# Moving the second token tile's transposes, merging its low-part products, and computing its norm as a sum of two scaled terms

### What does this kernel compute?

```python
def rms_norm(x, g):
    y = x * lax.rsqrt(jnp.mean(x * x, axis=-1, keepdims=True) + EPS)
    return y * g

# first block, each of two layers (mixer: convolution + latent attention, or conformer convolution)
x = x + rms_norm(mixer(rms_norm(x, g0)), g1)
x = x + rms_norm(jnp.square(jax.nn.relu(rms_norm(x, g2) @ w1)) @ w2, g3)
# second block
x = x + rms_norm(hybrid_mixer(rms_norm(x, attn_pre_norm)), attn_post_norm)
h = rms_norm(x, ffn_pre_norm)
x = x + rms_norm((jax.nn.silu(h @ w_gate) * (h @ w_up)) @ w_down, ffn_post_norm)
```

### What was edited?

In `wide_by_tile` the low-weight pass of the first piece no longer runs for tile 0 alone between the tiles; it runs once for all 256 tokens at the end. At the first projection tile 1's transposes stand between tile 0's two pieces, and at the other three calls they follow tile 0's second piece, with four filler products behind them. In the first norm, the squares, high parts and low parts of the two tiles are interleaved by halves on ScalarE and VectorE. At the boundaries in `SCALE_LATER`, tile 1's next norm is `post_1 * gain * rs_post + x * gain`, where `x * gain` and `post_1 * gain` are formed ahead of `rs_post`, and the residual is updated after it. Furthermore, the bias products of `pw2` stand inside `turn_normed`; in `w_in_2` the low-weight passes of the first two pieces for tile 1 stand right behind their high passes; and the first tall piece there does its low-weight part last. Left out of the diff: in `pw1`, the bias product moves from ahead of the stage to the middle of its first block, and VectorE's low part of that bias moves from the end of the first MLP to the start of `pw1`.

```diff
@@ -300,6 +300,7 @@
         SCALE_LATER = (1, 3)
         junk = AR(0, M, D)
         gain_rows = AR(2048, P, p=KD)
+        post_1, pre_1 = AR(4608, D), AR(5632, D)
         gain_col = st[:, 176:176 + KD]
         ss = st[:, 0:2]
         rstd = st[:, 2:4]
...
@@ -809,6 +810,27 @@
                         dve.wait_ge(S("ssq"), ssqs[0] + h + 1)
                         link(gain_half(1, h))
 
+                def gain_half_1(h):
+
+                    g = norms[0]
+                    dve.wait_ge(S("ssq"), ssqs[0] + h + 1)
+                    link(tt(post_1[:, half[h]], tall_out(ACC, 1)[:, half[h]], gain[g % 4][:, half[h]], ALU.mult))
+
+                def pre_half_1(h):
+
+                    link(tt(nrm[:, 1, half[h]], post_1[:, half[h]], gain[(norms[0] + 1) % 4][:, half[h]], ALU.mult))
+
+                def add_pre_1(g):
+
+                    next_rstd()
+                    ssqs[0] += 4
+                    for h in half:
+                        stt(nrm[:, 1, h], nrm[:, 1, h], rs_post[:, 1:2], pre_1[:, h], ALU.mult, ALU.add)\
+                            .then_inc(S("normed"), 1)
+                    for h in half:
+                        stt(x[:, 1, h], post_1[:, h], rs_post[:, 1:2], x[:, 1, h], ALU.mult, ALU.add)\
+                            .then_inc(S("x_new"), 1)
+
                 def post_add(m):
 
                     next_rstd()
...
@@ -856,15 +878,20 @@
                     post_gain(0)
                     if s in SCALE_LATER:
                         post_add_pre(s, 0, g + 1)
+                        link(tt(pre_1, x[:, 1, :], gain[(g + 1) % 4][:, :], ALU.mult))
+                        gain_half_1(0)
                     else:
                         post_add(0)
                         pre_tile(0, g + 1)
-                    post_gain(1, 0)
+                        post_gain(1, 0)
                     low_tile(0, TURN_BANK[s])
-                    post_gain(1, 1)
                     if s in SCALE_LATER:
-                        post_add_pre(s, 1, g + 1)
+                        pre_half_1(0)
+                        gain_half_1(1)
+                        pre_half_1(1)
+                        add_pre_1(g + 1)
                     else:
+                        post_gain(1, 1)
                         post_add(1)
                         lo_half(last + 2, 0)
                         pre_tile(1, g + 1)
...
@@ -900,16 +927,15 @@
                     for h in half:
                         tsc(nrm[:, m, h], x[:, m, h], rs_pre[:, m:m + 1], None, ALU.mult).then_inc(S("normed"), 1)
 
-                def first_low(m):
-
-                    for k0 in range(0, KD, TILE_STEP[m]):
-                        his[0] += 1
-                        dve.wait_ge(S("act_hi"), his[0])
-                        for k in range(k0, k0 + TILE_STEP[m]):
-                            ins = stt(act_hl[:, k, T + m * P:T + (m + 1) * P], turned_part(ACC, m, k, 1)[:, 0, :],
-                                      gain_col[:, k:k + 1], act_hl[:, k, m * P:(m + 1) * P].bitcast(F32),
-                                      ALU.mult, ALU.subtract)
-                        ins.then_inc(S("act_lo"), 1)
+                def first_low(m, k0):
+
+                    his[0] += 1
+                    dve.wait_ge(S("act_hi"), his[0])
+                    for k in range(k0, k0 + TILE_STEP[m]):
+                        ins = stt(act_hl[:, k, T + m * P:T + (m + 1) * P], turned_part(ACC, m, k, 1)[:, 0, :],
+                                  gain_col[:, k:k + 1], act_hl[:, k, m * P:(m + 1) * P].bitcast(F32),
+                                  ALU.mult, ALU.subtract)
+                    ins.then_inc(S("act_lo"), 1)
 
                 first_square(0)
                 dve.wait_ge(S("gain_turned"), 1)
...
@@ -917,10 +943,11 @@
                 dve.wait_ge(S("gain_col"), 1)
                 first_norm(0)
                 first_square(1)
-                first_low(0)
+                first_low(0, 0)
                 first_norm(1)
-                lo_until(0)
-                first_low(1)
+                first_low(0, 4)
+                first_low(1, 0)
+                first_low(1, 4)
                 lo_until(1)
                 norms[0] = 1
                 dve.sem_inc(S("gain_used"), 1)
...
@@ -1536,19 +1561,28 @@
                         act_high(turned(bank, 2 * j, 2), 2 * j, 2)
 
 
-                for m in range(M):
+                def first_square(m):
+
                     act.wait_ge(S(f"x_in{m}"), 16)
                     f(junk[:, m, 0:512], x[:, m, 0:512], ACT.Square, scale=1.0 / D ** 0.5, accum_out=ssx[:, 2 * m:2 * m + 1])\
                         .then_inc(S("first_sq"), 1)
+
+                def first_high(m, k0):
+
+                    turns[0] += 1
+                    act.wait_ge(S("turned"), turns[0])
+                    for k in range(k0, k0 + TILE_STEP[m]):
+                        ins = f(act_hl[:, k, m * P:(m + 1) * P], turned_part(ACC, m, k, 1)[:, 0, :], ACT.Copy,
+                                scale=gain_col[:, k:k + 1])
+                    ins.then_inc(S("act_hi"), 1)
+
+                first_square(0)
                 act.wait_ge(S("gain_col"), 1)
-                for m in range(M):
-                    for k0 in range(0, KD, TILE_STEP[m]):
-                        turns[0] += 1
-                        act.wait_ge(S("turned"), turns[0])
-                        for k in range(k0, k0 + TILE_STEP[m]):
-                            ins = f(act_hl[:, k, m * P:(m + 1) * P], turned_part(ACC, m, k, 1)[:, 0, :], ACT.Copy,
-                                    scale=gain_col[:, k:k + 1])
-                        ins.then_inc(S("act_hi"), 1)
+                first_high(0, 0)
+                first_square(1)
+                first_high(0, 4)
+                first_high(1, 0)
+                first_high(1, 4)
 
                 def wide_half(b):
                     piece_done(W_IN_WIDE[b] + 1)
...
@@ -2056,10 +2090,12 @@
                         return ins
 
                     for m in range(M):
-                        if m == 1 and turn_late:
+                        if m == 1 and not turn_between:
                             turn_m(turn_bank, 1)
                             keep_warm(turn_bank, 4)
                         for h in range(2):
+                            if m == 0 and h == 1 and turn_between:
+                                turn_m(turn_bank, 1)
                             pe.wait_ge(S("w_hi"), n + h + 1)
                             wh = pv_hl(w_hi, n + h)
                             for kk in range(4):
...
@@ -2067,17 +2103,12 @@
                                 for c in range(4):
                                     ins = mm(by_tile(ps[:, UP + c, :], m), wh[:, kk, c * P:(c + 1) * P],
                                              by_tile(act_hl[:, 4 * h + kk, :], m), m == 0 and h == 0 and kk == 0, False)
-                        if m == 0:
-
-                            if not turn_late:
-                                turn_m(turn_bank, 1)
-                            arrived(n)
-                            low_part(n, slice(0, P), range(4))
                     if between:
                         between()
+                    arrived(n)
                     arrived(n + 1)
                     for c in range(4):
-                        low_part(n, slice(P, T), (c,))
+                        low_part(n, slice(0, T), (c,))
                         ins = low_part(n + 1, slice(0, T), (c,))
                         if c == 3:
                             ins.then_inc(S("pe_piece"), 2)
...
@@ -2094,6 +2125,9 @@
                                 pe.wait_ge(S("normed"), normed[0] + k // 4 + 1)
                             else:
                                 pe.wait_ge(S("normed_1"), k // 4 + 1)
+                            if m == 1 and k == 4:
+                                for b in range(4):
+                                    mm(ps[:, ACC + b, :], sel[:, b % 2, :], bias_pw2, True, False)
                             if m == 0 and k >= 4:
                                 pe.wait_ge(S("z_odd" if k % 2 else "z"), k // 2 - 1)
                             ins = turn(z_bank(k)[:, m * P:(m + 1) * P], nrm[:, m, k * P:(k + 1) * P])
...
@@ -2118,7 +2152,7 @@
                     pe.wait_ge(S("rows_in"), 16 * 5)
                     turn(ps[:, ACC + 3, 0:VROWS], rows[0:VROWS, 0, :]).then_inc(S("cols"), 1)
 
-                wide_by_tile(W_IN_WIDE[0], ACC, turn_rows, turn_late=False)
+                wide_by_tile(W_IN_WIDE[0], ACC, turn_rows, turn_between=True)
                 lows[0] += TILE_LOWS
                 pe.wait_ge(S("cols_read"), 1)
                 for j, (k, kn) in enumerate(TALL_K):
...
@@ -2238,7 +2272,7 @@
 
                 def mlp(n0, s):
                     blocks = MLP_BLOCKS * s
-                    wide_by_tile(n0, ACC, out=True, turn_late=2 * s + 1 not in SCALE_LATER)
+                    wide_by_tile(n0, ACC, out=True)
                     lows[0] += TILE_LOWS
 
 
...
@@ -2414,11 +2447,12 @@
```

(38 more changed lines are left out.)

### What does the profiler show before the change?

One profiled execution on the slowest core, in us unless ns is written; L12 is line 12 of the kernel. 1 busy time (PEld: TensorE's weight loads), 2 busy tenths in 40 slices (PEclk: granted clock), 3 DMA queues, 4 the chain that ended last, 5 costly groups with the idle time before them and its releaser, 6 DMA issues.

```text
span 922.0 us, 13057 instructions
## 1 busy us (share of the span) xinstructions
PE 901.8 (98%) x4934; PEld 756.7 (82%) x4934; DVE 689.9 (75%) x725; ACT 268.9 (29%) x550; POOL 284.0 (31%) x182
## 2 busy tenths in 40 slices
PE   8999999999999999999999999999999999999997
PEld 6987788888887787688888888888867888888886
DVE  5779879777777775769877777669787687676774
ACT  3537441111112511342111111455586411111112
POOL 5100055444442332136444443200000243333331
PEclk9999999999999999999999999999999999999999
DMA  8851625655558265216655555366502356556641
GB/s 290 283 204 79 219 85 200 226 182 182 182 195 276 99 208 183 92 46 228 201 200 198 200 200 178 107 226 215 219 1 81 104 196 216 190 179 211 192 137 46
DMA packets 82376, 160.29 MB, mean 174 GB/s; under 512 B 5065, under 2 KB 40667, under 8 KB 82337
## 3 DMA queue, kind: packets, MB, share of 16 engines
q1 hardware_dynamic: 82176, 159.68, 50.5%
q10 hardware_dynamic: 160, 0.07, 0.0%
HBM read 158.68 MB, written 1.05 MB: 173 GB/s over the span
## 4 chain that ended last, share of the span: by engine, by line
PE 85%; DVE 8%; ACT 3%; issue 2%; POOL 1%; DMA 1%; DVEq 0%; SPq 0%; POOLq 0%; ACTq 0%
PE ps L1930 82%; PE ps L1934 3%; DVE w_lo L750 2%; ACT arena L1480 1%; DMA x_res<-in_x 1%; ACT w_hi L1476 1%; POOL st L638 0%; ACT arena L1831 0%; DVE nrm L839 0%; DVE st L1292 0%; DVE act_hl L1101 0%; DVE x_res L836 0%; ACT arena L1627 0%; POOL st L637 0%; DVE arena L1416 0%
## 5 line engine op out<-in xcount | busy, mean ns | idle before, releaser
L750 DVE TENSOR_TENSOR w_lo<-raw,w_hi 128x2048 fp32r<-128x2048 f32 (+3 forms) x140 | 325.9, 2354 | 40.0 <-POOL w_hi L731 21.7
L1930 PE MATMUL ps<-act_hl,w_hi 128*128 128x512 f32 (+1 forms) x1088 | 242.0, 369 | 3.6 <-DVE act_hl L909 2.6
L1930 PEld LDWEIGHTS ps<-act_hl,w_hi 128*128 128x128 f32 x1088 | 183.7, 191 | 33.8 <-issue 3.6
L1930 PE MATMUL ps<-w_hi,hl 128*128 128x512 f32 (+2 forms) x680 | 186.7, 384 | 0.6 <-DVE w_lo L750 0.6
L617 POOL TENSOR_SCALAR w_hi<-raw 128x2048 fp32r<-128x2048 f32 x56 | 137.3, 2452 | 157.3 <-PE ps L1930 148.5
L1930 PE MATMUL ps<-w_hi,act_hl 128*128 128x512 f32 (+3 forms) x656 | 181.1, 381 | 2.4 <-DVE w_lo L750 2.4
L1930 PEld LDWEIGHTS ps<-w_hi,hl 128*128 128x128 f32 (+1 forms) x680 | 125.7, 189 | 24.0 <-issue 0.8
L1930 PEld LDWEIGHTS ps<-act_hl,w_lo 128*128 128x128 f32 x1024 | 135.9, 190 | 8.4 <-DVE w_lo L750 0.3
L1930 PEld LDWEIGHTS ps<-w_hi,act_hl 128*128 128x128 f32 x656 | 118.6, 188 | 27.0 <-issue 4.1
L1930 PE MATMUL ps<-act_hl,w_lo 128*128 128x256 f32 (+1 forms) x1024 | 139.4, 281 | 0.0
L1930 PE MATMUL ps<-w_lo,hl 128*128 128x512 f32 (+1 forms) x356 | 108.4, 378 | 0.0
(11 more groups left out here) (212 smaller groups left out, 741.0 us busy)
## 6 DMA issues: line engine op xcount, KB each, us to landing
raw<-in_mlp_w SPq DMA_DIRECT2D x64, 1024.0 KB, 5.2
raw<-in_w_gate SPq DMA_DIRECT2D x22, 512.0 KB, 3.9
raw<-in_w_up SPq DMA_DIRECT2D x22, 512.0 KB, 4.9
raw<-in_w_down SPq DMA_DIRECT2D x11, 1024.0 KB, 5.0
raw<-in_odd_w_pw SPq DMA_DIRECT2D x16, 512.0 KB, 5.4
raw<-in_w_in SPq DMA_DIRECT2D x8, 1024.0 KB, 6.1
raw<-in_even_w_in SPq DMA_DIRECT2D x6, 1024.0 KB, 5.6
raw<-in_even_w_out SPq DMA_DIRECT2D x4, 1024.0 KB, 6.8
```

The lines of the kernel that those rows point to most:

```text
L750: tt(w_lo[slot_of(n)][:, 0:w], raw[slot_of(n)][:, 0:w], w_hi[slot_of(n)][:, 0:w].bitcast(F32), ALU.subtract).then_inc(S("w_split"), 1)
L1930: return pe.matmul(o, l, r, start=start, stop=stop, skip_group_check=True)
```

### How fast was the old version?

| what | value |
|---|---|
| time, median of 3 | 922.24 us (922.23 to 922.31) |
| the profiled execution | 923.78 us, span 922.0 us |
| TensorE matmul busy | 901.8 us, 98% of the span |
| TensorE weight loads busy | 756.7 us, 82% |
| VectorE busy | 689.9 us, 75% |
| ScalarE / GpSimd busy | 268.9 us / 284.0 us |
| chain that ended last | TensorE 85%, VectorE 8%, ScalarE 3% |
| mean granted TensorE clock | 0.997 |

### Did it help?

About level: a run takes 0.28% less time than it did.

The kernel after the change took 920.95 us (median of 15; 919.6 to 921.9), the kernel before 922.31 us (median of 15). The ratio is 0.9972 (95% interval 0.9964 to 0.9979), or 2.6 us less. One thing is needed to read these numbers: in some executions of either kernel TensorE's granted clock falls for a few microseconds, at places that change from one execution to the next, and a fall costs about 1 to 1.5 us. Of the 15 times before, 9 are without one (922.0 to 922.4 us), of those after only 6 (919.6 to 920.1 us); so the two medians lie only 1.4 us apart. Kernels are therefore compared here by executions whose mean clock was 0.999, and traces stretch by stretch. At that clock the span (some 1.8 us shorter than the time) was 917.7 to 918.3 us after the change; before it, 13 of 19 such executions had 920.2 to 920.7 us and the other six 921.4 to 921.7 us.

What follows compares the result with a forecast made beforehand. The prediction took TensorE, busy 98% of the span, to bound the kernel where the change acts. Gains of 2.0, 2.0, 0.8 and 0.3 us less 0.2 us lost sum to 4.9 us, giving 917.5 us, range 915.8 to 919.8.

Steps and rivals of the forecast that it cites:

- The input projection: Second block's input projection: the freed slots end a wait of 0.78 us for low weights; 0.8 us gained.
- The first projection: First projection: the transposes come earlier and the whole filler falls away; 2.0 us gained.
- The two MLPs: Into both MLPs: tile 1's products start 1.1 us earlier; 1.0 us net at each, 2.0 us together.
- The size of the merged pass: Merged low-weight pass: 32 products of 256 columns, 4.05 us against 3.94 us for 128 columns; only about 0.1 us more.
- The bias of `pw2`: Bias products in the norm's transposes: they fill gaps; 0.3 us gained.
- the last feed-forward: Into the last feed-forward: the norm gets no faster, the filler becomes idle time ahead of the transposes; 0.2 us lost.
- The rival, the clock: Idle gaps replacing fillers lower TensorE's clock: four stretches cost 6.8 us, about 924.1 us; chance of slower 0.04.

### Why the prediction had the direction right and the terms wrong

The prediction was 917.5 us, from terms of 4.9 us in all; measured is a ratio of 0.9972 (0.9964 to 0.9979), 2.6 us less. The kernel got faster mainly for two reasons, and the merged low-weight passes are neither of them. The new order in the second block's input projection (`w_in_2`) frees two weight slots earlier, which ended a wait for low weights: 1.06 us. And VectorE's bias operation left the end of the first MLP, where TensorE waited for low weights: 1.26 us, of which 0.46 us were given back. The rest is 0.55 us at the two MLPs and 0.28 us in the transposes ahead of `pw2`, less 0.17 us at the last feed-forward. The ratio makes 919.7 us, at the upper end of the predicted 915.8 to 919.8 us. That is luck: the terms that the prediction named brought 1.72 us of 4.9, and the 0.80 us of the bias, which it did not name, brought the time inside.

- **The input projection: right.** The prediction took 0.8 us from a wait of 0.78 us on low weights. In the kernel before with this order alone, the stretch around it took 28.60 us instead of 29.66 us, the same as with the whole change. VectorE had the low weights done 1.21 us ahead of the first tall piece, so that the earlier slots alone were enough.
- **The first projection: wrong, 2.0 us forecast, nothing found at equal clock.** The step that failed took the 1.98 us of the removed pass as gain. With the old opening put back into the changed kernel, at full clock, the tall products started at 26.91 us, against 27.04 us with the new one, and the span was 917.7 to 917.9 us, against 917.7 to 918.3 us. The new order moves VectorE's low weights behind all its low parts of the activations, and the merged pass had to wait 1.91 us for them and started at 23.13 us, where the old opening's last pass starts at 23.12 us. The 1.46 us by which the two traces differ in the opening are clock: before, 32 products of it took 5.56 us in a stretch at 0.72, and 4.07 us in the same order at 1.00. One trace of the old opening was about 1.1 us slower on top of a fall, with VectorE's first low weights taking 4.00 us instead of 2.28 us; whether the new opening spares that in some executions stays open.
- **The two MLPs: wrong, 2.0 us forecast, 0.55 us found.** Tile 1 did start earlier on TensorE, by 0.89 us measured from tile 0's start in the first MLP (forecast 1.1). The step that failed took this earlier start, less the longer merged pass, as the gain of the stage. VectorE sets the start of the second block: it was still making low weights until 134.85 us when ScalarE's copy was ready at 134.22 us, and the second block's products waited 0.72 us for its squares. With VectorE's first squares put ahead of the fourth piece's low weights, that wait fell to 0.23 us and the stretch from 15.03 to 14.53 us. With the removed pass put back, the stretch stayed at 15.03 us. So the merged pass gained nothing here. What is left for the 0.28 us at each MLP is the two-term norm and the changed order on VectorE, whose first square comes that much earlier; the two were not run apart.
- **The size of the merged pass: read wrongly, priced nearly right.** The prediction took the old last pass as 32 products of 128 columns. A timeline row names the shape of its first product only; 16 of the 32 have 256 columns. The merged pass takes 4.00 us, against 3.84 us of the old last pass at the second MLP: 0.16 us more, where the prediction has 0.1.
- **The bias of `pw1`: missed.** The prediction gave it no term. TensorE waited 1.63 us for low weights there, with the bias's operation on VectorE (1.22 us where nothing delays it) in front of them. With the operation put back alone, the wait was 1.64 us again and the kernel 1.1 to 1.4 us slower than the change. In turn, TensorE's two bias products had filled a wait for the norm; in the middle of the block they cost 0.46 us. With both put back the kernel was 0.6 to 0.9 us slower.
- **The bias of `pw2` and the last feed-forward: the sizes right.** Forecast 0.3 us gained and 0.2 us lost, neither with a row for its size; found 0.28 and 0.17 us in the traces. The bias of `pw2` was not run apart. With the pass back, the feed-forward took the 16.05 us of before within 0.01 us.
- **The rival, the clock: real, but not the loss that the sum lacks.** The prediction's other side was that the gaps left by the fillers lower the clock, at 1.7 us for each of four places. The gap of 2.32 us at the last feed-forward stood in stretches at 1.00 in the trace of the change. In one trace, that of the kernel with VectorE's squares ahead, a gap of 2.33 us there was followed by 6 us at 0.80, and from tile 0 to the second block it took 17.29 us instead of 16.22 us. So a fall there cost 1.1 us in that execution; that the gap brings it about is not shown. The other falls seen were in the opening and in the second block's attention. Whether the change makes falls more frequent stays open: the mean clock was 0.999 in 6 of 15 executions of the change, in 6 of 10 with the fillers put back, and in 19 of 53 of the kernel before. The shortfall of the sum is there at full clock as well.

The prediction began with TensorE being busy 98% of the span. It is 98% after the change, too, with 2.4 us gone. The Trainium skill's page "Perfetto Trace Analysis", section "Identifying the Most-Contended Engine", says that matmul busy share is not a good measure of how near TensorE is to its limit. The two pages of this case agree: the share stayed, and the two largest gains came out of waits of 0.78 and 1.63 us.

### What carries over to other kernels?

A pass that fills a wait is worth nothing when it is removed, unless what ends the wait comes earlier too: follow the engine that ends it up to the next point where the two meet, here VectorE's queue up to the next block's squares. Go through every wait of the engine that sets the time, also those far from the main edit, and ask for each moved operation which queue it leaves and whether it filled a wait where it stood. Before two traces are subtracted, compare the granted clock stretch by stretch.

### What did the hardware show that was not expected?

The granted clock fell in single executions, at places that differ between executions of the same order. The old opening ran at a mean of 0.72 from 12 to 18 us in one trace and at 1.00 in another; so in the first one TensorE ran part of that time at 1.2 GHz instead of 2.4 GHz. The new opening did the same elsewhere, in the changed kernel with VectorE's low part of the `pw1` bias put back (timeline of TensorE):

```profile
23.21 5.56 PE L1966 MATMUL ps<-act_hl,w_lo 128*128 128x256 f32 x32 [1.90 <-DVE w_lo L751]
```

These 32 products took 4.08 us in the trace of the change, after the same wait (1.91 us). This fall cost 1.5 us, more than the change gained in any stretch at equal clock (1.26 us at most). The next one came behind the gap of the last feed-forward, in the changed kernel with VectorE's first squares put ahead of the fourth piece's low weights (stretches: length, busy us and count of PE, PEld, DVE, ACT, POOL, granted clock, DMA share, GB/s):

```profile
722.00:727.00 5.00, 4.97 (x37) 4.55 (x36) 3.81 (x6) 2.29 (x6) 1.94 (x3) 1.00 0.01 3
727.00:730.00 3.00, 0.70 (x4) 0.70 (x5) 1.99 (x3) 0.20 (x2) 1.01 (x2) 0.84 0.00 0
730.00:736.00 6.00, 6.00 (x39) 5.09 (x39) 4.75 (x4) 3.00 (x3) 0.00 (x0) 0.80 0.13 22
```

TensorE was nearly full until 727 us, idle for 2.3 us of the next 3 us, and then at the lower level for part of 6 us. A fall came without a long gap, too: with the old opening put back into the changed kernel, the clock was 0.50 from 676 to 678 us, in the second block's attention, and the longest wait of TensorE in the 20 us before was 0.39 us. The Trainium skill's page "TensorE: Matmul & The Clock Gate", section "Part 1: The HAM clock gate", says that the chip watches activity in a window that runs freely and does not begin with the kernel, so that the moment of a change of clock varies from run to run. The traces agree in that the same order ran at 0.72 and at 1.00 in the opening, and the same gap was followed by 0.80 and by 1.00; what tips one execution was not tried.
